# First blocks of both sequences: norm parts between the chunks of the larger groups, first tiles of x loaded alone, exchanged weight buffers

**Profiler page.** How to read it: one execution, slowest core, us unless ns; L and a number is a source line. 1 busy time by engine, 2 the same in 40 slices (tenths; PEclk the granted TensorE clock), 3 DMA queues, 4 the chain that set the end, 5 groups by cost and what they waited for, 6 DMA issues and landing times.

```text
span 2895.6 us, 37811 instructions; the slowest of 8 cores (2884.1 to 2895.6 us)
## 1 busy us (share of the span) xinstructions
PE 2698.7 (93%) x12797; PEld 1154.8 (40%) x13048; DVE 1386.6 (48%) x1922; ACT 954.3 (33%) x1247; POOL 181.7 (6%) x229
## 2 busy tenths in 40 slices
PE   4999999898999899999979999998889998999997
PEld 2444444432322344444434444444233233444443
DVE  2443434645445743333574343457354467343436
ACT  2211112577777111111341111136778760111113
POOL 1000000220000100000010000003100010000001
PEclk9999999999999999999979999998999999999999
DMA  9112223211120142113470221141020105022202
GB/s 223 17 31 36 44 44 95 74 25 20 39 88 1 30 94 37 21 31 60 111 209 2 44 44 18 27 124 52 17 59 30 59 1 88 1 44 44 44 1 117
DMA packets 31416, 155.44 MB, mean 54 GB/s; under 512 B 4224, under 2 KB 4608, under 8 KB 22272
## 3 DMA queue, kind: packets, MB, share of 16 engines
q0 software_dynamic: 11504, 77.21, 15.9%
q1 hardware_dynamic: 19728, 75.80, 7.3%
HBM read 200.84 MB, written 29.36 MB: 79 GB/s over the span
## 4 chain that ended last, share of the span: by engine, by line
PE 86%; DVE 5%; issue 4%; ACT 2%; DMA 2%; POOL 0%; DVEq 0%; SPq 0%; ACTq 0%; POOLq 0%
PE pp L927 20%; PE pp L931 20%; PE pp L950 20%; PE pp L810 8%; PE pp L797 5%; PE pp L888 3%; PE pp L964 2%; PE pp L823 2%; PE pp L785 1%; DVE hbuf L1186 1%; DMA xs<-x 1%; ACT arena L1068 1%; PE pp L854 1%; PE pp L922 1%; PE pp L865 1%
## 5 line engine op out<-in xcount | busy, mean ns | idle before, releaser
L1032 ACT ACTIVATE arena<-pp 128x512 f32<-128x512 f32 x352 | 210.2, 597 | 1526.4 <-PE pp L927 1481.7
L950 PE MATMUL pp<-arena 128*128 128x512 bf16 x2758 | 649.9, 382 | 27.3 <-DVE xs L1224 21.5
L1210 DVE TENSOR_TENSOR arena<-pp,arena 128x512 bf16<-128x512 f32 x336 | 232.4, 692 | 908.0 <-PE pp L931 905.6
L927 PE MATMUL pp<-hm,arena 128*128 128x512 bf16 x2627 | 640.8, 385 | 10.3 <-DVE hm L1159 6.3
L931 PE MATMUL pp<-hm,arena 128*128 128x512 bf16 x2635 | 634.0, 381 | 2.8
L1068 ACT ACTIVATE arena<-pp 128x1024 bf16<-128x1024 f32 x512 | 519.9, 1024 | 164.7 <-PE pp L797 99.6
L1224 DVE SCALAR_TENSOR_TENSOR xs<-pp,xs 128x512 f32<-128x512 f32 x768 | 503.8, 688 | 114.7 <-PE pp L950 64.0
L950 PEld LDWEIGHTS pp<-arena 128*128 128x128 bf16 (+1 forms) x2816 | 272.9, 98 | 390.7 <-issue 89.2
L927 PEld LDWEIGHTS pp<-hm,arena 128*128 128x128 bf16 x2688 | 264.1, 99 | 329.9 <-issue 26.9
L931 PEld LDWEIGHTS pp<-hm,arena 128*128 128x128 bf16 x2688 | 264.2, 98 | 321.5 <-issue 10.6
L810 PE MATMUL pp<-arena 128*128 128x512 bf16 x972 | 293.3, 390 | 10.0 <-issue 6.7
(11 more groups left out here) (90 smaller groups left out, 1212.7 us busy)
## 6 DMA issues: line engine op xcount, KB each, us to landing
arena<-ffn_groups POOLq DMA_DIRECT2D x60, 1024.0 KB, 16.8
xs<-x SPq DMA_DIRECT2D x32, 512.0 KB, 11.7
y<-xs SPq DMA_DIRECT2D x32, 512.0 KB, 2.8
park<-xs SPq DMA_DIRECT2D x24, 512.0 KB, 3.2
xs<-park SPq DMA_DIRECT2D x24, 512.0 KB, 8.2
xs<-csmat SPq DMA_DIRECT2D x4, 2048.0 KB, 15.4
xs<-rope SPq DMA_DIRECT2D x8, 512.0 KB, 3.8
xs<-w_out_rows POOLq DMA_DIRECT2D x2, 2048.0 KB, 20.2
```

The source lines that it names most:

```text
L927: ins = pe.matmul(bank(q), lhsT=wg[:, d, ci * 128:(ci + 1) * 128], rhs=rhs(d), start=(d == 0), stop=(d == 7))
L950: ins = pe.matmul(bank(b), lhsT=ab[lo:128, ci, cols], rhs=wd[lo:128, ci, dh * 512:(dh + 1) * 512], start=(ci == 0), stop=(ci == n_c - 1))
L1032: act.activation(out=out, in_=bank(k % 2 * 2, 64 if half else 128), func=AF.Silu).then_inc(*tick("silu", tag[1:]))
L1210: dve.tensor_tensor(out=actb[o % 2][:, ci, :], in0=bank(k % 2 * 2 + 1), in1=silub[k % 2], op=ALU.mult) \
```

**Timings so far.**

- time, median of 3 runs: 2894.2 us (2892.63 to 3090.19)
- profiled execution, its time: 2897.14 us
- its span (slowest core; cores 2884.1 to 2895.6): 2895.6 us
- TensorE matmul busy: 2698.7 us (93%)
- VectorE, ScalarE, GpSimd busy: 48%, 33%, 6%
- mean granted TensorE clock of the cores: 0.968 to 0.973
- TensorE's share of the chain that ended last: 86%

**Computes.**

```python
def rms_norm(x, g):
    xf = x.astype(jnp.float32)
    y = xf * lax.rsqrt(jnp.mean(xf * xf, axis=-1, keepdims=True) + EPS)
    return (y * g.astype(jnp.float32)).astype(x.dtype)

def swiglu(h, w_gate, w_up, w_down):
    return (jax.nn.silu(h @ w_gate) * (h @ w_up)) @ w_down

# D_MODEL 1024, BATCH 16, SEQ 2048, D_FF 2752
x = x + 0.5 * swiglu(rms_norm(x, ffn1_norm), ffn1_w_gate, ffn1_w_up, ffn1_w_down)
h = rms_norm(x, mix_norm)
u = h @ w_in
...
x = x + jnp.concatenate([f_out, a_out], axis=-1) @ w_out
x = x + 0.5 * swiglu(rms_norm(x, ffn2_norm), ffn2_w_gate, ffn2_w_up, ffn2_w_down)
return rms_norm(x, final_norm)
```

**Patch.**

`gate_up` takes a list of norms and spreads their parts over the chunks of its group. Sequence 0: the norm of the next block goes between the chunks of group 1. At the start GpSimd holds back the load of the short group until tile 1 of x has landed, and that of group 1 until tile 3 has. At the border, blocks of group 0 and group 1 of sequence 1 alternate with the last blocks of group 5 of sequence 0. The two large weight buffers are exchanged in the second feed-forward of sequence 0, so that group 1 of sequence 1 goes into the buffer of group 4, and is asked for ahead of group 2.

```diff
--- before.py
+++ after.py
@@ -137,13 +137,16 @@
             self.give(("T", s, n, T))
             self.put("tr", s, n, T)
 
-    def gate_up(self, s, which, gi, tb, extra=None):
+    def gate_up(self, s, which, gi, tb, extra=()):
+
         self.block[(s, which, gi, tb)] = len(self.block)
-        for ci in range(len(GROUPS[gi])):
+        parts = [(e, part) for e in extra for part in range(4)]
+        n = len(GROUPS[gi])
+        for ci in range(n):
             self.chunk[(s, which, gi, tb, ci)] = len(self.chunk)
             self.put("gu", s, which, gi, tb, ci)
-            if extra:
-                self.norm_tiles(*extra, ci)
+            for e, part in parts[len(parts) * ci // n:len(parts) * (ci + 1) // n]:
+                self.norm_tiles(*e, part)
 
     def down(self, s, which, gi, tb, between=((), (), (), ())):
 
@@ -288,20 +291,20 @@
         for b in range(4):
             self.put("xload", 0, b)
         self.put("gain", 0, "m")
-        prev = None
+        for part in range(4):
+            self.norm_tiles(0, 1, 0, part)
+        self.turn_block(0, 1, 0)
         for b in range(4):
-            for part in range(4):
-                self.norm_tiles(0, 1, b, part)
-            self.turn_block(0, 1, b)
             self.gate_up(0, 1, 0, b)
-            if prev:
-                self.down(0, 1, *prev)
-            self.gate_up(0, 1, 1, b)
+            if b:
+                self.down(0, 1, 1, b - 1)
+            self.gate_up(0, 1, 1, b, [(0, 1, b + 1)] if b < 3 else ())
+            if b < 3:
+                self.turn_block(0, 1, b + 1)
             self.down(0, 1, 0, b)
-            prev = (1, b)
         for s in range(NSEQ):
 
-            prev = self.middle_groups(s, 1, (0, 3) if s else (1, 3))
+            prev = self.middle_groups(s, 1, (1, 3))
             self.gate_up(s, 1, LAST, 0)
             self.down(s, 1, *prev)
             self.put("ldin", s)
@@ -311,11 +314,11 @@
             self.gate_up(s, 1, LAST, 1)
             self.down(s, 1, LAST, 0)
             self.put("park", s, 0)
-            self.gate_up(s, 1, LAST, 2, (s, "m", 0))
+            self.gate_up(s, 1, LAST, 2, [(s, "m", 0)])
             self.down(s, 1, LAST, 1)
             self.put("park", s, 1)
             self.turn_block(s, "m", 0)
-            self.gate_up(s, 1, LAST, 3, (s, "m", 1))
+            self.gate_up(s, 1, LAST, 3, [(s, "m", 1)])
             self.down(s, 1, LAST, 2)
             self.put("park", s, 2)
             self.turn_block(s, "m", 1)
@@ -372,63 +375,56 @@
             more = s + 1 < NSEQ
             self.gate_up(s, 2, LAST, 0)
             self.down(s, 2, *prev)
-            if more:
-                self.put("ldshort", s + 1, 1)
-                self.put("ld", s + 1, 1, 2)
-                self.put("gain", s + 1, 1)
-                self.put("xload", s + 1, 0)
-            self.gate_up(s, 2, LAST, 1, (s + 1, 1, 0) if more else None)
-            self.down(s, 2, LAST, 0)
-            if more:
-                self.turn_block(s + 1, 1, 0)
             if not more:
-                self.gate_up(s, 2, LAST, 2, (s, "f", 0))
+                self.gate_up(s, 2, LAST, 1)
+                self.down(s, 2, LAST, 0)
+                self.gate_up(s, 2, LAST, 2, [(s, "f", 0)])
                 self.down(s, 2, LAST, 1)
                 self.down(s, 2, LAST, 2)
                 for part in range(4):
                     self.norm_tiles(s, "f", 1, part)
-                self.gate_up(s, 2, LAST, 3, (s, "f", 2))
+                self.gate_up(s, 2, LAST, 3, [(s, "f", 2)])
                 self.down(s, 2, LAST, 3, [[("sq", s, "f", T), ("rs", s, "f", 3, T)] + ([("y", s, "f", T - 1)] if T > 12 else [])
                                           for T in range(12, 16)])
                 self.put("y", s, "f", 15)
                 continue
-            for b in range(4):
-                if b < 2:
-                    self.gate_up(s, 2, LAST, b + 2, (s, "f", b))
-                    if more:
-                        self.put("xload", s + 1, b + 1)
-                    self.down(s, 2, LAST, b + 1)
-                    continue
-                if b == 2:
-                    if more:
-                        for part in range(4):
-                            self.norm_tiles(s + 1, 1, 1, part)
-                        self.gate_up(s + 1, 1, 0, 0)
-                        self.turn_block(s + 1, 1, 1)
-                    self.down(s, 2, LAST, 3)
-                    if more:
-                        self.put("ld", s + 1, 1, 1)
-                    for part in range(4):
-                        self.norm_tiles(s, "f", 2, part)
-                    if more:
-                        self.put("xload", s + 1, 3)
-                        self.gate_up(s + 1, 1, 0, 1)
-                        self.down(s + 1, 1, 0, 0)
-                        for part in range(4):
-                            self.norm_tiles(s + 1, 1, 2, part)
-                        self.turn_block(s + 1, 1, 2)
-                else:
-                    for part in range(4):
-                        self.norm_tiles(s, "f", 3, part)
-                    if more:
-                        self.gate_up(s + 1, 1, 0, 2)
-                        self.down(s + 1, 1, 0, 1)
-                        for part in range(4):
-                            self.norm_tiles(s + 1, 1, 3, part)
-                        self.put("gain", s + 1, "m")
-                        self.turn_block(s + 1, 1, 3)
-                        self.gate_up(s + 1, 1, 0, 3)
-                        self.down(s + 1, 1, 0, 2)
+
+            n = s + 1
+            self.put("ldshort", n, 1)
+            self.put("ld", n, 1, 1)
+            self.put("gain", n, 1)
+            self.put("xload", n, 0)
+            self.gate_up(s, 2, LAST, 1, [(n, 1, 0)])
+            self.down(s, 2, LAST, 0)
+            self.turn_block(n, 1, 0)
+            self.gate_up(s, 2, LAST, 2, [(s, "f", 0)])
+            self.put("xload", n, 1)
+            self.down(s, 2, LAST, 1)
+            self.gate_up(n, 1, 0, 0)
+            self.down(s, 2, LAST, 2)
+            self.gate_up(n, 1, 1, 0, [(s, "f", 1)])
+            self.put("xload", n, 2)
+            self.down(n, 1, 0, 0)
+            self.gate_up(s, 2, LAST, 3, [(n, 1, 1)])
+            self.down(n, 1, 1, 0)
+            self.turn_block(n, 1, 1)
+            self.gate_up(n, 1, 0, 1)
+            self.down(s, 2, LAST, 3)
+            self.put("ld", n, 1, 2)
+            self.gate_up(n, 1, 1, 1, [(s, "f", 2), (n, 1, 2)])
+            self.put("xload", n, 3)
+            self.down(n, 1, 0, 1)
+            self.turn_block(n, 1, 2)
+            self.gate_up(n, 1, 0, 2)
+            self.down(n, 1, 1, 1)
+            self.gate_up(n, 1, 1, 2, [(n, 1, 3), (s, "f", 3)])
+            self.put("gain", n, "m")
+            self.turn_block(n, 1, 3)
+            self.down(n, 1, 0, 2)
+            self.gate_up(n, 1, 0, 3)
+            self.down(n, 1, 1, 2)
+            self.gate_up(n, 1, 1, 3)
+            self.down(n, 1, 0, 3)
         return self
 
 
@@ -502,16 +498,19 @@
             return ap.bitcast(BF16) if dt == BF16 else ap
 
 
-        def weight_views(gi):
+        def offset(s, which, gi):
+            return 24 * ((gi + 1 + (s == 0 and which == 2)) % 2)
+
+        def weight_views(s, which, gi):
             if gi == 0:
                 wgu = view(60, 4).rearrange("p (c f) -> p c f", c=8)
                 return (wgu[:, :, 0:128], wgu[:, :, 128:256], view(64, 2).rearrange("p (c f) -> p c f", c=8),
                         view(66, 4).rearrange("p (c f) -> p c f", c=2))
-            o = 24 * ((gi + 1) % 2)
+            o = offset(s, which, gi)
             return (view(o, 8).rearrange("p (c f) -> p c f", c=8), view(o + 8, 8).rearrange("p (c f) -> p c f", c=8), None,
                     view(o + 16, 8).rearrange("p (c f) -> p c f", c=4))
 
-        wsem = lambda gi: "S" if gi == 0 else ("A" if gi % 2 else "B")
+        wsem = lambda s, which, gi: "S" if gi == 0 else ("B" if offset(s, which, gi) else "A")
         actb = [view(48 + 4 * j, 4).rearrange("p (c t) -> p c t", c=4) for j in range(2)]
         silub = [view(56 + 2 * j, 2, F32) for j in range(2)]
 
@@ -670,7 +669,7 @@
             w = Waits(pool)
 
             def short(s, which):
-                wd = weight_views(0)[3]
+                wd = weight_views(s, which, 0)[3]
                 if which == 2:
                     w.wait_ge(*after("dn", (s, 1, 0, NT - 1, 1)))
                 elif s:
@@ -686,19 +685,22 @@
 
                     w.wait_ge(*after("pe_w", (s, 15, 1)))
                 elif s:
-                    w.wait_ge(*after("dn", (s - 1, 2, LAST if gi == 1 else LAST - 1, NT - 1, 1)))
-                o = 24 * ((gi + 1) % 2)
-                pool.dma_start(out=view(o, 8), in_=group_d[which][gi - 1, 0]).then_inc(*tick("wgt" + wsem(gi), (s, which, gi, 0), 16))
-                pool.dma_start(out=view(o + 8, 8), in_=group_d[which][gi - 1, 1]).then_inc(*tick("wgt" + wsem(gi), (s, which, gi, "up"), 16))
```

(21 more changed lines are left out.)

**Effect.** The kernel needs nearly the same time, 0.36% less.

The changed kernel takes 2885.2 us (median of 8 runs; the kernel before 2894.6), a ratio of 0.9964 with a 95% interval of 0.9947 to 0.9981. It is faster by 9.4 us, a fifth of the forecast 46 us, and outside the forecast range.

The account below looks back on a forecast made before the run. With TensorE busy for 93% of the span, only its idle or lower-clock places could be recovered: 12 (start) + 14 (gaps) + 20 (border) = 46 us, giving 2848 us, with 2831 to 2870 in 8 of 10 cases.

Parts of the forecast that it names:

- the start: First matmuls of sequence 0: first gate near 22 us instead of 38.1, group 1 near 33 instead of 45; 12 us won.
- the two later gaps of sequence 0: Norms between blocks of sequence 0: 4.4 us idle plus some 2.5 us of low clock each, 14 us won together.
- the border: Passage from sequence 0 to sequence 1: 32 us estimated lost before, 12 us of loss left, so 20 us won.
- eight norm parts in four chunks: At the border: 5.0 us of squares or 5.3 us of scaling in 3.4 us of matmuls, twice.
- 12 us of loss: Part of the border's estimated 32 us left unrecovered, for crowded norm parts and late x of block 3.
- The late tile: At the border: x of block 3 waits for stores and group 2's load; counted within the 12 us of loss.
- The norm hides, as TensorE needs 3.4 us a chunk: Sequence 0: a norm placed between chunks is hidden, so the idle and low clock, 7 us per gap, are won.
- the first gap: First of the gaps between blocks of sequence 0, counted within the start's 12 us, not the later gaps' 14.
- x of block 1 comes behind the weights: At the start: x of block 1 arrives only behind group 1's gate and up weights (2.1 MB, 13 us).
- The strongest case for a slower kernel: Start and border: squares of unlanded tiles hold up ScalarE's activations, clock drops; 25 us lost in each, about 2898 us.

**Why the prediction was wrong.**

It forecast 46 us: 12 at the start, 14 in the two later gaps of sequence 0, 20 at the border. 9.4 us came (2894.6 to 2885.2 us, ratio 0.9964, 0.9947 to 0.9981). The direction was right; the terms were not: the start gave 6, the border nothing, and the two gaps 9.9 on the mean core and 1.5 on the slowest.

**The main cause: each group that carries a norm ends with scaled tiles in VectorE's queue just where TensorE needs VectorE next.** The norm's work did go under the matmuls, but its last part follows the last chunk. At the border two norms share one group, so four scaled tiles of 1.22 us each stand there. At the first such place they are ahead of the adds that free the banks of group 0's `down`, at the second ahead of the copies that free those of the transposes. TensorE of the slowest core waits 5.4 us at each (3.9 to 5.9 on the others), and the lower clock follows. With the parts of these two norms spread over the group before as well, and nothing else changed, four tiles became two, the first wait 1.75 us, and the border, from the first transposes of sequence 1's first block to its group 2, took 187.8 us instead of 201.1 (means of the cores). The kernel took 2869.1 us: 16 us of the missing 37. With the norms of blocks 2 and 3 of sequence 0 begun one group earlier instead, it took 2873.3 us: 12 us. With both it took 2860.1 us, 34.5 us below the kernel before. On the mean core these are 6 at the start, 17 in the two gaps and 12 at the border. What stays missing is 6 us at the start and 8 at the border, less 3 that the gaps gave above their forecast.

**The border was to give 20 us and gave none.** Over that stretch the kernel before took 199.7 us and the changed one 201.1 (means of the cores; 203.2 and 202.7 on the slowest). With the old border put back, and the rest as changed, the ratio to the kernel before stayed 0.9964. The new order waited as long as the old: the waits of TensorE over 0.9 us add up to 12.0 to 16.5 us before, by core, and to 13.3 to 15.6 us after. The forecast saw that eight norm parts in four chunks make 5.0 us of squares or 5.3 us of scaling against 3.4 us of matmuls, but allowed 12 us of loss for it in all. Two places alone lost about 11 us each, an estimate from rows: the `down` of group 0 took 12.1 and 13.8 us, where the same 16 matmuls take 5.0 at full clock in sequence 0, with slow transposes and gates behind it. The late tile that the forecast also put into those 12 us did not occur: ScalarE waited for no transfer at the border, on any core. The step that failed was to compare sums per chunk instead of asking what stands in the queue at the moment the group ends.

**The two gaps were to give 7 us each.** These are the gaps in front of blocks 2 and 3 of sequence 0. The price of the first was near: 8.0 us, by the same block with the norm out of the way (40.7 us before, 32.7 then); over both it was 16.8 us on the mean core (83.4 us from block 1 to block 3 before, 66.6 then). But the gap did not go. A wait of 2.0 us stayed in front of the last two transposed tiles, and where the clock fell behind it the block took 41.0 us, as much as before; where it did not, 34.9. So six cores of eight gained some 12 of the forecast 14 us over both gaps (from block 1 to block 3 they took 71.1 to 72.0 us), and the slowest gained 1.5 us (84.3 to 82.7). The time is that of the slowest core, and among eight there was one that fell at both gaps in either of two profiled executions of the changed kernel. How much of the gain shows in a time is in part luck: its executions took 2877.6 to 2892.1 us. "The norm hides, as TensorE needs 3.4 us a chunk" was the failed step: it hides all but its last two tiles, and those decide about the clock.

The Trainium skill's page "TensorE: Matmul & The Clock Gate" (What's actually happening) says that the gate follows how busy TensorE has been recently, and that its monitor runs freely, not in step with the kernel. The traces agree: behind the same instructions with the same 2.0 us of waits the clock fell on 3 of 16 occasions in one execution and on 7 of 16 in another; without the wait it fell on none of 16. The same page of the Trainium skill (Architectural detail: the array is 16× 32×32, not 1× 128×128) says that VectorE works its queue strictly in order; the traces agree, as the adds began only when the fourth scaled tile was done. VectorE had even stood idle for 0.45 us in front of those tiles, while products of the `down` that began 2.2 us before them were waiting to be added.

**The start was to give 12 us, the first gap included.** It gave 6: the second chunk of group 0 in block 1 is reached at 72.1 us on the mean core, before at 78.1. The first gate matmul came at 25.7 us (about 22 forecast), group 1 at 38.3 (33 forecast), because its weights had not landed for 7.3 us. Most of the 6 us is the norm between the chunks, not the load order: with the old load order put back, the first gate was at 38.0 us again, block 1 was reached at 73.6, and the kernel took 2882 us. Block 3 was reached at 145.6 us in both, in part by chance, as the clock fell at fewer gaps with the old order. That x of block 1 comes behind the weights was in the forecast; that it eats the rest was not. ScalarE waited 4.6 us for its first tile (4.0 to 6.2 by core), and the transposes 2.3 us for the first scaled one; with the old order ScalarE waited for none.

The strongest case for a slower kernel (squares of tiles that have not landed hold up activations and drop the clock, 25 us lost in each of two places) did not come about. It named the right kind of trouble in one of its places: that 4.6 us wait is of this kind, though TensorE's chunks ran on beside it and paid only at the transposes. At the border it was VectorE's queue and not a late tile: moving norm parts, with no transfer taken away, won 13 us there.

What stays open: why the clock falls on one core and not on another behind the same wait, and what the exchanged buffers are worth without the new order of blocks.

**What to carry to other kernels.**

When work is put between matmul chunks, look at what the engine's queue holds when the last chunk ends, not only at its busy time per chunk: let the last part end a chunk early, so that transposes and bank-freeing adds find the engine free. A gap that shrinks but does not vanish may give almost nothing: here 2.0 us of waits, where 4.4 us had been idle, left a block as slow as before wherever the clock fell behind them, and with eight cores the unluckiest is the one that counts. A head start at the beginning is worth what is left of it where the matmuls next catch up with the transfers.

**What the runs showed of the hardware that was not expected.**

A fall of TensorE's clock from 2.4 to 1.2 GHz came behind 2.0 us of waits in two pieces (1.4 and 0.6 us) around short transposes, in 10 of 32 places of two executions, and added 6.1 us to a block (34.9 to 41.0 us), three times the wait. Behind a wait of 0.55 us, three times at the border, it did not come; behind a single wait of 1.75 us, with 8 matmuls in 2.4 us ahead of it, it came on all eight cores (the 8 matmuls that followed took 4.4 us on seven of them and 3.4 on one). With the norms of the border spread, it came behind another such wait on six cores of eight. Without a wait, 32 transposes in 1.95 us with full matmuls on both sides never brought it (0 of 16 places).
